# Reordering value tiles, one query and four gate blocks in a hybrid attention and RWKV decoder step

## The chip, the cores and the metric

The kernel runs on the 8 cores of one Trainium2 chip, as one program on every core with other data. Each core computes 128 of the 1024 prompt positions (and two positions before them, which the convolution needs) and one of the eight sample rows. The cores exchange nothing. The metric is the device time of the slowest core in microseconds; lower is better. TensorE (PE) multiplies, VectorE (DVE), ScalarE (ACT) and GpSimd (POOL) work on its results, and SyncE (SP) issues most transfers. Each engine works through its own instructions in order and waits on semaphores.

## The reference, cut to what matters

```python
xn = rms_norm(x, g1);  proj = xn @ w_in
q, k, v, pr, g_att, g_rwkv = split(proj)
q, k = rms_norm(q), rms_norm(k)              # per head of 64
o_att = merged(dilated attention of 3 groups of 4 heads: (window, dilation) = (128,1), (512,4), (2048,16))
# RWKV-7: per token t, 8 heads, state S of 64 x 64
S = S * w_t + (S @ -kk_t) (kk_t * a_t)^T + v_t k_t^T;   y_t = S @ r_t
merged = sigmoid(g_att) * (o_att @ w_attn_out) + sigmoid(g_rwkv) * (o_rwkv @ w_rwkv_out)
x = x + merged @ w_o
x = x + (silu(conv3(gate)) * conv3(val)) @ w_down,  [gate, val] = rms_norm(x, g2) @ w_up
```

## The kernel before, in words

The recurrence is computed by chunks of 128 positions, eight chunks, all heads. For each chunk a triangular system must be solved. Its 32 x 32 diagonal blocks are inverted by forward substitution, half of the heads on DVE (step "inv", lines 645 and 649) and half on POOL ("inv_pool"), and DVE then makes a transposed copy of the result ("invT", line 1477). SP stores both to DRAM (put_inverses, line 718) and loads them back chunk by chunk in another layout, with that chunk's triangle (ntc, line 736) and right sides (line 737): load_chunk, called as "solve" for chunks 0 and 1 and, for chunk i + 2, after the second half of step "Z" of chunk i. Per chunk PE then runs a chain of small steps: cross (line 2129), jt (2140), jx (2149), c64 (2158), j64 (2167), Z (2178), GC (2189, 2190), chain (2201). After most of them DVE copies the result out of PSUM and the next step needs the copy; ACT copies the result of Z.

Other projections stand between these steps. A query ("q", line 1851) and a gate ("ga", line 2116) are 8 matmuls each of 128 x 132, on one weight block straight from the ring wraw. A group of value tiles ("V", line 1991) needs two weight blocks, which are split into a high and a low part: ACT rounds the block (step "round", line 1126) and POOL subtracts (step "split", line 851); a tile is 24 matmuls of 128 x 256. Group 2 has 9 value tiles (coarse), group 1 has 6 (middle), group 0 has 3. Queries are normed: "kn" is a small product on PE, a square root on ACT, a reciprocal and a product on DVE (lines 1457, 1465), and the last of these frees the PSUM bank. Projections use four banks in turn and steps of the solve with the gates four others; the next user of a bank waits until the one four before it has been read.

The order is one list, STEPS; each engine walks through it and does its share of each step. The list BLOCKS gives the order of the weight blocks of 512 KB. They go through a ring of four: function weights issues the load of block n on SP only when block n - 4 has been used, and SP waits there. "ahead" asks for the blocks up to four after the one named. In BLOCKS the two value blocks of group 1 stand behind the last query (28 and 29) and gates 0 and 1 follow (30 and 31).

Around the change the list before reads: queries 0 to 2; rest of the inverse on DVE; invT with the stores; 9 coarse tiles; rounding of block 28; queries 3 to 5; solve (chunks 0, 1); rounding of block 29; gates 0 and 1; then middle tile, cross 0, middle tile, jt and jx 0, middle tile, cross 1, c64 0, middle tile, jt and jx 1, j64 0, middle tile, Z 0, last middle tile, c64 1, GC 0, gate 2, j64 1, cross 2, gate 3, jt and jx 2, gate 4, first tile of group 0, Z 1, and so on to cross 3, the single-row scores (line 2012), the heads, the merge and the feed-forward part (lines 2303 and 2313).

Of the kernel before, what the change touches and what calls it, by code (L numbers as in the profile page):

```python
# [39 lines left out]
G, H = 3, 4  # L40
# [30 lines left out]
def pieces_of(b):  # L71

    if b[0] in ("la", "k", "v"):
        return [(342 * p, 342) for p in range(3)]
    if b[0] in ("r", "gl"):
        return [(R0, RWN)]
    if b[0] == "K":
        g = b[1]
        return [(f, K_PIECES[g]) for f in range(K_FROM[g], T, K_PIECES[g])]
    if b[0] == "q":  # L80
        return [(O0, W)]
    return []
# [6 lines left out]
STEPS = [("norm",), ("la",), ("lora", 0, 0), ("squares", 0), ("third",), ("gl",), ("lora", 0, 1)]  # L89
# [10 lines left out]
KEYS = [("K", g, c, p) for g in range(G) for c in range(2) for p in range(len(pieces_of(("K", g, c))))]  # L100
NORMED = KEYS + [("q", j) for j in range(2 * G)]
# [3 lines left out]
def normed(steps, lag=2):  # L105

    out = []
    for n, x in enumerate(steps):
        out += [x] + ([("kn", NORMED.index(steps[n - lag]))] if n >= lag else [])
    return out + [("kn", NORMED.index(x)) for x in steps[-lag:]]  # L110


def tiles_of(g):

    return [("V", g, t) for t in range(8 - TILE0[g] + 1)]
# [14 lines left out]
    if _x == ("K", 2, 1, 0):  # L130
        STEPS += _inv_pool[:12]
STEPS += [("split", 2), ("round", 2, 1), ("round", 2, 0)] + _inv_pool[12:]
for _x in normed(NORMED[len(KEYS):len(KEYS) + 3]):
    STEPS += [_x] + ([_inv.pop(0), _inv.pop(0)] if _x[0] == "kn" else [])
STEPS += _inv + [("invT",)] + tiles_of(2) + [("split", 1), ("round", 1, 1), ("clear",)]
GATES = [("ga", n) for n in range(2 * KD)]
STEPS += normed(NORMED[len(KEYS) + 3:]) + [("solve",), ("round", 1, 0)] + GATES[:2] + [("prepare",), ("solve2",), ("gains",)]


_v1, _v0 = tiles_of(1), tiles_of(0)  # L140
STEPS += [_v1[0], ("cross", 0), _v1[1], ("jt", 0), ("jx", 0), _v1[2], ("cross", 1), ("c64", 0), _v1[3], ("jt", 1), ("jx", 1),
          ("j64", 0), _v1[4], ("Z", 0), _v1[5], ("c64", 1), ("split", 0), ("round", 0, 1), ("round", 0, 0), ("GC", 0), GATES[2], ("j64", 1), ("chain", 0),
          ("cross", 2), GATES[3], ("jt", 2), ("jx", 2), GATES[4], _v0[0]]
STEPS += [("Z", 1), ("c64", 2), _v0[1], ("GC", 1), ("j64", 2), _v0[2], ("attend",), ("chain", 1), ("cross", 3), ("ssc",), GATES[5],
          ("jt", 3), ("jx", 3), ("single_exp",)]
STEPS += [("smp", 0), ("Z", 2), ("c64", 3), GATES[6], ("smp", 1), ("GC", 2), ("spt",), ("j64", 3), GATES[12], ("chain", 2), ("cross", 4),
# [14 lines left out]
LAG = 2  # L161

UNNORMED = 2
V_AFTER = {("q", 1): 2, ("q", 5): 1, ("ga", 2): 0}


def blocks_of(step):
    if step[0] == "la":
        return list(FIRST_BLOCKS)
    if step in V_AFTER:  # L170
        return [step, ("V", V_AFTER[step], 1), ("V", V_AFTER[step], 0)]
    if step[0] in ("gl", "r", "q", "ga"):
# [24 lines left out]
B_AT = {b: n for n, b in enumerate(BLOCKS)}  # L197
# [181 lines left out]
class Tally:  # L379
# [21 lines left out]
    def loaded(self, name, key=0):  # L401
        return self.mark(name, key, 16)

    def at(self, name, key=0):
        if self.known is None:
            return self.sem(name), 1
        return self.sem(name), self.known[name, key]
# [11 lines left out]
def build(nc, ins, outs, tally, ctx):  # L419
# [181 lines left out]
    def w_ready(b):  # L601
        return ("w1_lo" if b in FIRST_BLOCKS else "w_lo"), b
# [24 lines left out]
    def block_used(b):  # L627

        if b[0] in ("ga",):
            return "unit", b  # L630
        if b[0] == "ro":
            return "ro_out", 2 * b[1] + 1
        if b[0] == "ao":
            return "unit", ("ao", 4 * b[1] + 3)
        if b[0] in ("wo", "up", "dn"):
            return "late", b
        return "proj", last_piece(b)
# [22 lines left out]
    def _(sp):  # L660
        next_block = [0]

        def weights(upto):

            while next_block[0] < min(upto, NB):
                n = next_block[0]
                if n >= NR:
                    b = BLOCKS[n - NR]
                    if b[0] in SPLIT:
                        sp.wait_ge(*at(*w_ready(b)))  # L670
                    else:
                        sp.wait_ge(*at(*block_used(b)))
                sp.dma_start(wraw[:, n % NR], ins["wst"][n].rearrange("p (k c) -> p k c", k=KD))\
                    .then_inc(*loaded(f"w_loaded{n % NR}", n))
                next_block[0] += 1
# [33 lines left out]
                             blk_d[4 * s:4 * s + 4].rearrange("a q i j k -> (a q i) (j k)")).then_inc(*loaded("blk_loaded"))  # L709

        def put_inverses():
            weights(B_AT["q", 2 * G - 1] + 2)
            sp.wait_ge(*at("inv_step", BL - 2))
            sp.wait_ge(*at("inv_step_pool", BL - 2))
            for a, t in enumerate((inv, blk)):
                if a:
                    sp.wait_ge(*at("inverted"))
                sp.dma_start(tb_d[a].rearrange("(s h) q i j k -> (h q i) s (j k)", s=2),
                             t[:].rearrange("p s j k -> p s (j k)")).then_inc(*loaded("tb_stored"))
# [94 lines left out]
        def end():  # L814
# [3 lines left out]
            for m_, ns in enumerate(BANKS_Y):  # L818
# [7 lines left out]
             "pb": products_b, "K": lambda g, c, p: ahead(("K", g, c)), "q": lambda j: ahead(("q", j)),  # L826
             "early": lambda: ahead(("K", 1, 0)), "ao": lambda n: ahead(("ao", n // 4)),
             "split": operands, "solve": solve, "solve2": solve2, "attend": attend, "invT": put_inverses, "Z": solved, "GC": maps, "ga": lambda n: ahead(("ga", n)),
             "merge": merge, "wo": wo, "norm2": norm2, "ffn": ffn, "end": end})

# [1615 lines left out]
```

## Time and profile before

| | |
|---|---|
| median of 3 runs | 702.6 us (702.35 to 702.64) |
| profiled execution, its time | 702.37 us |
| its span, slowest core (7) | 700.6 us |
| spans of the eight cores | 689.8 to 700.6 us |
| PE busy | 651.5 us (93% of the span) |
| DVE, ACT, POOL busy | 371.9, 237.3, 110.7 us |

A page of the profile counts busy time by engine, draws the span in 40 slices and follows the chain of work that ended last. In a timeline a row is start, duration, engine, line, operation with its output and inputs, and the count of instructions; a bracket at its end is the idle time of that engine before it and what ended it. The trace is of core 7 unless another is named.

### The profile page before, as it was taken

To read this page: it belongs to the slowest core of one execution; us is meant where nothing else is said; L and a number is where in the kernel's file an instruction comes from. 1 tells how busy PE (TensorE), PEld (TensorE's weight loads), DVE (VectorE), ACT (ScalarE), POOL (GpSimd) and SP (SyncE) were. 2 spreads that over 40 slices of the span, in tenths; PEclk is the share of its full clock that TensorE was granted. 3 is DMA by queue.
4 is the path that set the end of the run, shared out by engine and by line. 5 is a ranking of instruction groups with operands and counts; after the bars stand their busy time and mean duration, and the time that the engine had idled before them with its cause. 6 is when DMAs were issued, how large, how long until landed. Compare 5 with 4: busy or idle time off the path is not lost.

```text
span 700.6 us, 14413 instructions; the slowest of 8 cores (689.8 to 700.6 us)
## 1 busy us (share of the span) xinstructions
PE 651.5 (93%) x5971; PEld 595.5 (85%) x5971; DVE 371.9 (53%) x693; ACT 237.3 (34%) x536; POOL 110.7 (16%) x170
## 2 busy tenths in 40 slices
PE   4999999999998999895799999999999899999898
PEld 3789989989987898794798686888798899999897
DVE  0992854647458559899123353466646444222223
ACT  4546436424443222312112130333343034333332
POOL 0001301201107145582402000000000000000000
PEclk9999999999999999998699999599999999999999
DMA  8801265352252261405938924313312888778776
GB/s 259 260 8 32 61 170 154 94 158 74 91 163 64 71 215 32 150 3 188 216 104 218 272 51 131 88 37 117 118 61 91 267 268 286 270 270 276 256 269 211
DMA packets 79547, 107.27 MB, mean 153 GB/s; under 512 B 28759, under 2 KB 58906, under 8 KB 79418
## 3 DMA queue, kind: packets, MB, share of 16 engines
q1 hardware_dynamic: 60644, 94.78, 44.4%
q10 hardware_dynamic: 18838, 11.57, 5.4%
q8 instruction: 48, 0.79, 0.5%
q14 instruction: 17, 0.14, 0.1%
HBM read 92.03 MB, written 17.71 MB: 157 GB/s over the span
## 4 chain that ended last, share of the span: by engine, by line
PE 66%; DVE 17%; DMA 10%; issue 3%; SPq 2%; ACT 1%; POOL 0%; DVEq 0%; POOLq 0%; ACTq 0%
PE bank L1836 14%; PE bank L2303 9%; DMA wraw<-in_wst 6%; PE bank L2313 4%; PE bank L2116 3%; DVE krt L1457 3%; PE bank L1991 2%; PE bank L2178 2%; DVE inv L649 2%; DMA ntc<-nq 2%; PE bank L1940 2%; PE bank L2283 2%; PE bank L2090 2%; DVE itmp L645 2%; PE bank L1930 2%
## 5 line engine op out<-in xcount | busy, mean ns | idle before, releaser
L1836 PE MATMUL bank<-xhi,whi 128*128 128x342 f32 (+2 forms) x312 | 102.7, 329 | 6.8 <-DVE xlo L1287 3.3
L1836 PE MATMUL bank<-xhi,wlo 128*128 128x342 f32 (+2 forms) x312 | 99.7, 320 | 0.0
L1836 PE MATMUL bank<-xlo,whi 128*128 128x342 f32 (+2 forms) x312 | 99.6, 319 | 0.0
L2303 PE MATMUL bank<-xn,wraw 128*128 128x132 f32 x672 | 80.4, 277 | 2.5 <-DMA wraw<-in_wst 2.4
L2303 PEld LDWEIGHTS bank<-xn,wraw 128*128 128x128 f32 x672 | 77.4, 190 | 3.9 <-DMA wraw<-in_wst 3.6
L1836 PEld LDWEIGHTS bank<-xhi,whi 128*128 128x128 f32 x312 | 59.5, 191 | 13.5 <-issue 6.3
L1836 PEld LDWEIGHTS bank<-xlo,whi 128*128 128x128 f32 x312 | 59.4, 190 | 0.4
L1836 PEld LDWEIGHTS bank<-xhi,wlo 128*128 128x128 f32 x312 | 59.4, 190 | 0.0
L909 POOL COPY uo<-ug 128x5 f32<-128x5 f32 x44 | 8.3, 188 | 308.1 <-ACT ug L1237 308.1
L851 POOL TENSOR_TENSOR wlo<-wraw,whi 128x1024 fp32r<-128x1024 f32 x18 | 45.4, 2526 | 59.2 <-ACT whi L1126 58.2
L1784 DVE SCALAR_TENSOR_TENSOR cv<-ug,par,cv 128x131 f32<-128x131 f32 x44 | 15.6, 355 | 72.8 <-ACT cv L1241 72.4
L2313 PE MATMUL bank<-hh__149,wraw 128*128 128x131 f32 x352 | 43.1, 276 | 2.5 <-issue 2.5
L2116 PE MATMUL bank<-xown,wraw 128*128 128x132 f32 x256 | 36.0, 300 | 9.1 <-DMA wraw<-in_wst 9.1
L2313 PEld LDWEIGHTS bank<-hh__149,wraw 128*128 128x128 f32 x352 | 40.9, 189 | 3.4 <-issue 3.3
L2116 PEld LDWEIGHTS bank<-xown,wraw 128*128 128x128 f32 x256 | 33.6, 208 | 9.9 <-issue 9.3
L1457 DVE RECIPROCAL krt<-krt 128x342 f32<-128x342 f32 (+3 forms) x18 | 31.7, 1762 | 13.0 <-ACT krt L1146 13.0
L1235 ACT ACTIVATE ug<-bank 128x130 f32<-128x130 f32 x44 | 12.2, 278 | 74.5 <-PE bank L2303 70.1
L849 POOL TENSOR_SCALAR whi<-wraw 128x1024 fp32r<-128x1024 f32 x12 | 14.8, 1233 | 140.2 <-PE bank L1836 132.9
L1991 PE MATMUL bank<-whi,xhi 128*128 128x256 f32 x120 | 35.8, 298 | 0.4 <-POOL wlo L851 0.4
L1991 PE MATMUL bank<-whi,xlo 128*128 128x256 f32 x120 | 34.7, 289 | 0.0
L1991 PE MATMUL bank<-wlo,xhi 128*128 128x256 f32 x120 | 34.6, 288 | 0.0
L1192 ACT ACTIVATE cols<-bank 128x512 f32<-128x512 f32 x16 | 9.4, 598 | 57.1 <-PE bank L2178 57.1
(338 smaller groups left out, 1308.0 us busy)
## 6 DMA issues: line engine op xcount, KB each, us to landing
wraw<-in_wst SPq DMA_DIRECT2D x128, 512.0 KB, 5.0
xraw<-in_xp SPq DMA_DIRECT2D x6, 684.0 KB, 10.9
nq<-nts ACTq DMA_DIRECT2D x16, 256.0 KB, 3.2
rd<-rst ACTq DMA_DIRECT2D x4, 1024.0 KB, 5.5
ntc<-nq SPq DMA_DIRECT2D x8, 512.0 KB, 4.8
cols<-rd SPq DMA_DIRECT2D x8, 512.0 KB, 5.9
bd_<-bst ACTq DMA_DIRECT2D x4, 512.0 KB, 4.3
bb<-bd_ SPq DMA_DIRECT2D x8, 256.0 KB, 6.2
```

The lines of the kernel that those rows point to most:

```text
L645: TT(part, blk[:, half, j, j + 1:BL].unsqueeze(2).broadcast_to(shape), inv[:, half, j, 0:j + 1].unsqueeze(1).broadcast_to(shape), ALU.mult ...
L649: TT(rows, rows, part, ALU.add).then_inc(*mark(step_done, j))
L849: nc.gpsimd.tensor_scalar(hi, raw, 1.0, 0.0, ALU.mult, ALU.add).then_inc(*mark("w_hi", b))
L851: nc.gpsimd.tensor_tensor(lo, raw, hi.bitcast(F32), ALU.subtract)\
L1457: nc.vector.reciprocal(r, r).then_inc(*mark("k_rstd", n))
L1784: STT(c, u[:, 1:1 + UC], par1("cw1", n), c, ALU.mult, ALU.add).then_inc(*mark("tap1", n))
L1836: last = MM(bank[n % 4][:, 0:w], w_[a][:, k], xp[c][:, k, first:first + w], start=(k == 0 and (a, c) == (0, 0)), stop=(k == KD - 1 and a = ...
L1930: last = MM(outs_[hh][:, j * P:(j + 1) * P], left[f[hh], chunk(i)], cp[f[hh], chunk(i)], start=True, stop=True)
L1991: last = MM(bank[n % 4][0:rows, 0:H * HD], left, wp[a][:, :, k], start=(k == 0 and (a, b) == (0, 0)), stop=(k == KD - 1 and a == 1))
L2116: last = MM(out[:, 0:W], wraw[:, B_AT[b] % NR, k], xown[:, k, 2:RWN], start=(k == 0), stop=(k == KD - 1))
L2303: last = MM(bank[n % 4][:, 0:W], wraw[:, B_AT[b] % NR, k], (xg if n < UNNORMED else xn2)[:, k], start=(k == 0), stop=(k == KD - 1))
L2313: last = MM(bank[4 + n // 3][:, n % 3 * UC:(n % 3 + 1) * UC], wraw[:, B_AT[b] % NR, n], hh_[:, k % 2], start=(k == 0 and n % 3 == 0), stop ...
```

## The change

```diff
@@ -130,17 +130,17 @@
     if _x == ("K", 2, 1, 0):
         STEPS += _inv_pool[:12]
 STEPS += [("split", 2), ("round", 2, 1), ("round", 2, 0)] + _inv_pool[12:]
-for _x in normed(NORMED[len(KEYS):len(KEYS) + 3]):
+for _x in normed(NORMED[len(KEYS):len(KEYS) + 4]):
     STEPS += [_x] + ([_inv.pop(0), _inv.pop(0)] if _x[0] == "kn" else [])
 STEPS += _inv + [("invT",)] + tiles_of(2) + [("split", 1), ("round", 1, 1), ("clear",)]
 GATES = [("ga", n) for n in range(2 * KD)]
-STEPS += normed(NORMED[len(KEYS) + 3:]) + [("solve",), ("round", 1, 0)] + GATES[:2] + [("prepare",), ("solve2",), ("gains",)]
-
-
-_v1, _v0 = tiles_of(1), tiles_of(0)
-STEPS += [_v1[0], ("cross", 0), _v1[1], ("jt", 0), ("jx", 0), _v1[2], ("cross", 1), ("c64", 0), _v1[3], ("jt", 1), ("jx", 1),
-          ("j64", 0), _v1[4], ("Z", 0), _v1[5], ("c64", 1), ("split", 0), ("round", 0, 1), ("round", 0, 0), ("GC", 0), GATES[2], ("j64", 1), ("chain", 0),
-          ("cross", 2), GATES[3], ("jt", 2), ("jx", 2), GATES[4], _v0[0]]
+STEPS += [("round", 1, 0)] + normed(NORMED[len(KEYS) + 4:]) + [("solve",)] + tiles_of(1) + [("prepare",), ("solve2",), ("gains",)]
+
+
+_v0 = tiles_of(0)
+STEPS += [("cross", 0), GATES[0], ("jt", 0), ("jx", 0), GATES[1], ("cross", 1), ("c64", 0), GATES[2], ("jt", 1), ("jx", 1),
+          ("j64", 0), GATES[3], ("Z", 0), ("c64", 1), ("split", 0), ("round", 0, 1), ("round", 0, 0), ("GC", 0), ("j64", 1), ("chain", 0),
+          ("cross", 2), ("jt", 2), ("jx", 2), GATES[4], _v0[0]]
@@ -161,7 +161,7 @@
-V_AFTER = {("q", 1): 2, ("q", 5): 1, ("ga", 2): 0}
+V_AFTER = {("q", 1): 2, ("q", 5): 1, ("ga", 3): 0}
@@ -709,7 +709,7 @@
         def put_inverses():
-            weights(B_AT["q", 2 * G - 1] + 2)
+            weights(B_AT["V", 1, 0] + 1)
```

Query 3 is projected before the coarse tiles, on the bank that the fourth coarse tile then takes. The six middle tiles run in one stretch behind queries 4 and 5, both of their blocks rounded behind the coarse tiles. Block 29 is asked for before the stores of the inverses and not behind them. Gates 0 to 3 stand where middle tiles stood between cross 0 and Z 0, one each; no projection stands any more between Z 0 and j64 1, nor between cross 2 and jt 2. Gate 3 changes places with the blocks of group 0 in BLOCKS (it is block 33 now). What is computed is the same, and no instruction is added or taken away on PE, DVE, ACT or POOL.

## Rows read from the trace of the kernel before

**Rows 1.** Page: header, clock granted by slice (tenths), and the chain that ended last.

```profile
span 700.6 us, 14413 instructions; the slowest of 8 cores (689.8 to 700.6 us)
...
PEclk9999999999999999998699999599999999999999
...
PE 66%; DVE 17%; DMA 10%; issue 3%; SPq 2%; ACT 1%; POOL 0%; DVEq 0%; POOLq 0%; ACTq 0%
```

**Rows 2.** Timeline of PE: the four waits for transfers between 324 and 398 us.

```profile
333.61 5.76 PE L2116 MATMUL bank<-xown,wraw 128*128 128x132 f32 x32 [9.11 <-DMA wraw<-in_wst]
...
345.21 1.07 PE L2129 MATMUL bank<-ti,ntc 32*32 32x32 f32 x32 [3.00 <-DMA ntc<-nq]
...
375.93 0.69 PE L2129 MATMUL bank<-ti,ntc 32*32 32x32 f32 x32 [0.68 <-DMA ntc<-nq]
...
397.73 0.69 PE L2129 MATMUL bank<-ti,ntc 32*32 32x32 f32 x32 [1.44 <-DMA ntc<-nq]
```

**Rows 3.** Windows: stretch, length, busy by engine, granted clock, DMA share, GB/s.

```profile
348.00:351.00 3.00, 3.00 (x16) 3.00 (x15) 0.00 (x0) 0.00 (x0) 0.00 (x0) 0.50 1.03 285
...
399.00:402.00 3.00, 3.00 (x5) 0.45 (x4) 0.87 (x2) 0.00 (x0) 0.00 (x0) 0.50 1.14 320
```

**Rows 4.** Timeline of the transfers that SP issues: first issue of chunks 0, 2 and 3.

```profile
336.25 0.36 SPq L732 DMA_DIRECT2D ti<-tbd  x1
...
367.29 0.33 SPq L732 DMA_DIRECT2D ti<-tbd  x1
...
387.52 0.43 SPq L732 DMA_DIRECT2D ti<-tbd  x1
```

**Rows 5.** Timeline of ACT: a coarse tile, the last coarse tile and rounding, a middle tile.

```profile
298.16 0.39 ACT L1153 ACTIVATE vv<-bank 128x256 f32<-128x256 f32 x1 [2.46 <-PE bank L1991]
...
317.99 0.37 ACT L1155 ACTIVATE vtail<-bank 6x256 f32<-6x256 f32 x1 [2.42 <-PE bank L1991]
318.27 1.04 ACT L1126 ACTIVATE whi<-wraw 128x1024 fp32r<-128x1024 f32 x1
...
351.57 0.38 ACT L1153 ACTIVATE vv<-bank 128x256 f32<-128x256 f32 x1 [8.94 <-PE bank L1991]
```

**Rows 6.** Timeline of POOL: the low parts of blocks 28 and 29.

```profile
319.48 2.36 POOL L851 TENSOR_TENSOR wlo<-wraw,whi 128x1024 fp32r<-128x1024 f32 x1 [2.31 <-ACT whi L1126]
333.43 2.35 POOL L851 TENSOR_TENSOR wlo<-wraw,whi 128x1024 fp32r<-128x1024 f32 x1 [11.60 <-ACT whi L1126]
```

**Rows 7.** Timeline of DVE: a query normed, end of the inverse, stores landed, a solve copy.

```profile
299.25 0.96 DVE L1457 RECIPROCAL krt<-krt 128x132 f32<-128x132 f32 x1
300.25 0.35 DVE L1465 SCALAR_TENSOR_TENSOR qn<-bank,par,krt 128x132 f32<-128x132 f32 x1
...
302.52 0.78 DVE L649 TENSOR_TENSOR inv<-inv,itmp 128x252 f32<-128x252 f32 x1
...
319.56 2.35 DVE L649 TENSOR_TENSOR inv<-inv,itmp 128x60 f32<-128x60 f32 x1
...
322.40 2.18 DVE L1477 COPY blk<-inv 128x2048 f32<-128x2048 f32 x1
...
331.41 0.91 DVE L1501 MEMSET ti<- 64x1024 f32 x1 [0.63 <-DMA tbd<-blk]
...
376.72 0.86 DVE L1623 COPY cols<-bank 32x256 f32<-32x256 f32 x2
```

**Rows 8.** Timeline of PE: c64 1, gate 2 and j64 1 behind Z 0; Z 1.

```profile
369.91 1.14 PE L2158 MATMUL bank<-ti,ntc 64*64 64x64 f32 x16
...
372.11 2.07 PE L2116 MATMUL bank<-xown,wraw 128*128 128x132 f32 x16
...
374.11 1.14 PE L2167 MATMUL bank<-cols 64*64 64x64 f32 x16
...
384.35 1.95 PE L2178 MATMUL bank<-cols 128*128 128x128 f32 x16
```

**Rows 9.** Timeline of PE on core 4: cross 3.

```profile
403.77 1.06 PE L2129 MATMUL bank<-ti,ntc 32*32 32x32 f32 x32 [6.41 <-DMA ntc<-nq]
```

## Prediction, made before the changed kernel was run

> **What bounds the kernel now.** I read the page's header first, then the clock by slice and the chain [rows 1]: PE carries 66% of the chain, so the question is where PE stands still or runs slowly near the change. The clock line has its only low digits in the 19th and 20th slice (315 to 350 us) and in the 26th (438 to 455 us). In the timeline of PE between 324 and 398 us four waits are for transfers [rows 2]: 9.11 us for gate 0's block, and 3.00, 0.68 and 1.44 us for cross 0, 2 and 3. Together 14.2 us.
>
> The long waits cost twice. Windows behind them show the granted clock at 0.50, the lower level of 1.2 GHz, while PE is fully busy [rows 3]. Against rows at 2.4 GHz: gates 0 and 1 took 5.76 us, while one takes 2.0 (372.11 to 374.11), so 1.7 lost [rows 2, 8]; cross 0 took 1.07 where cross 2 took 0.69, 0.4 lost [rows 2]; the tile behind it ran from 346.3 to 351.57, 5.3 us, where a tile is due every 2.85 (0.39 + 2.46), 2.4 lost [rows 2, 5]; the scores behind cross 3 ran at 0.50 over the whole row of 399 to 402 and a little beside it, half of that, 1.7, lost [rows 3]. Together 6.2 us. So 20.4 us of this stretch are waits and their echo.
>
> Why the first two waits are there: the inverse ends on DVE at 322.40, its copy at 324.58 [rows 7]; SP issues block 29 and the gates only behind both stores. Block 29 is rounded late, POOL ends its low part at 335.78 [rows 6], and because the ring holds SP until then, chunk 0 begins at 336.25 [rows 4]. The stores had landed at 331.4 [rows 7].
>
> **The change, part by part.** *Query 3 ahead of the coarse tiles.* From the end of the coarse tiles to the first wait (317.99 to 324.50) PE has three queries and three norm products, 2.2 us each [rows 2, 5]; one of them only moves. But the fourth coarse tile takes its bank and must wait until DVE has normed it. In the trace query 2 is normed at 300.60, four pieces of the inverse follow until 303.30, and a norming takes 1.35 us (299.25 to 300.60), so query 3's bank comes free at 304.65 [rows 7]. The second coarse tile ended at 298.16 [rows 5], the third began there; moved by 2.2 it is due at 300.35 and waits for query 2's bank until 300.6, the fourth is due at 303.45 and waits until 304.65. New wait: 1.5 us. The coarse tiles so end at T = 317.99 + 2.2 + 1.5 = 321.7.
>
> *Both middle blocks rounded behind the coarse tiles.* Block 29 loads during the coarse tiles, since the ring only wants query 3 used. Behind T come ACT's rounding and POOL's low part: POOL starts 1.5 us after the tile's end (317.99 to 319.48) and needs 2.36 for each block [rows 5, 6], so T + 6.2. PE has two queries with their norm products meanwhile, to T + 4.3. New wait: 1.9 us, in place of the 9.11. The middle tiles then run for 6 x 2.85 = 17.1 us, T + 23.3 = 345.0.
>
> *Chunk 0 and the stores.* DVE gets query 3's norming into its inverse (+1.35), but loses one long row: a product on 60 elements took 2.35 us where one on 252 took 0.78, while POOL ran a 2.36 us low part [rows 6, 7]. In the new order POOL's low part comes at T + 1.5 = 323.2, when the inverse has ended (322.4 + 1.35 - 2.1 = 321.6; the 2.1 is an estimate from 2.35 less a share of 0.78). The stores then land no later than before, 331.4. SP's ring loads before "solve" (gates 0 to 3) wait for the low part of block 29 at T + 6.2 = 327.9, ahead of the stores' landing. Chunk 0 so begins near 331.5 to 332.5 (the memset of ti, 0.91, stands in between [rows 7]), not 336.25. From first issue to cross it took 8.96 us (336.25 to 345.21 [rows 2, 4]): ready at 341.5, three us before PE. The wait of 3.00 goes. If the stores came 3 us later, it would come back by as much.
>
> *Gates as fillers.* Between cross 0 and Z 0 each DVE copy (0.86, [rows 7]) is covered by a gate of 2.0 us as it was by a tile. I add nothing: a gate alone cost its 2.0 in the trace as well [rows 8].
>
> *Behind Z 0.* Chunk 2 is asked for when Z 0 ends. Before, that was 367.27, and cross 2 started at 375.93, 8.65 us later [rows 2, 4]. PE filled it with the last middle tile, c64 1, GC 0, gate 2 and j64 1. Tile and gate are now ahead of Z 0. What is left: c64 1 to j64 1, 369.91 to 375.25, less the gate's 2.0 [rows 8] = 3.3 us. So PE waits 5.3 us before cross 2, where it waited 0.7. Then jt 2 needs DVE's copy of cross 2 with no gate in front: 0.86 + 0.1 = 0.95 us new. At most, if the transfers of chunk 2 take as long as chunk 3's, 10.2 us (387.52 to 397.73 [rows 4]), the wait is 6.9; the least is some 4.5, if the transfers gain from SP's being idle before.
>
> *Cross 3.* Chunk 3 was issued 1.2 us after Z 1's end (386.30 to 387.52 [rows 4, 8]), with the masks' issues ahead of it on SP. In the new order "split 0" comes right behind Z 0 with the blocks' rounding next, so the masks go out earlier against Z 0, and SP is free when Z 1 ends. Chunk 3 then takes 8.65 us, while PE has 10.0 us of work there (386.3 to 397.73 less 1.44). The wait of 1.44 goes.
>
> *The clock.* The 5.3 us wait is like those behind which the rows show the lower level; I charge 2.2 us (half of the 4 to 6 us at 0.50 behind a wait of 3.00 [rows 2, 3], less the wait for jt 2 in it). Behind 1.9 us (middle tiles) I charge 1.7 as behind 1.44 [rows 2, 3]; it may be zero, as with 0.68.
>
> **The sum.** Waits: 14.2 - (1.5 + 1.9 + 5.3 + 0.95) = 4.6. Clock: 6.2 - (2.2 + 1.7) = 2.3. Gain 6.9 us, of which the 1.44 and 1.7 at cross 3 come last. Behind that the order is the old one and PE is the bound, so I pass it on whole. 702.4 (the profiled execution, 1.8 above its span) less 6.9 is 695.5; the median is 0.2 above that execution: 695.7.
>
> The Trainium skill, "SBUF — State Buffer", section "Who interferes with whom", says that DVE work with two inputs in SBUF, or a DVE copy in a two-port mode, and a POOL operation that reads SBUF shut each other out for a whole instruction, whichever came first. The pair of rows of 2.35 and 2.36 us agrees. It speaks against the change at one place, told as a rival below (the copy).
>
> **Rivals.** *Better (691.5 to 694).* The clock holds through the 1.9 us wait and chunk 2 lands early: 1.7 + 0.8 more, 693.2. Core 7's low stretch in the 26th slice has nothing to do with the change and may fall elsewhere. 12%.
>
> *The copy meets the low part.* DVE's transposed copy takes 2.18 us [rows 7] and by the sum ends at 323.8, just after POOL could start at 323.2. If it holds POOL off for all of its 2.18 us, the middle tiles start that much later: 697.9; with the clock behind a wait of 4.1 us some 1.3 more (3.0 in place of 1.7), 699. For: one such row in this trace. Against: by the sum they overlap by less than 1 us. 8%.
>
> *Half the gain (698 to 701).* Chunk 2 takes chunk 3's 10.2 us and the lower clock stays on through gate 4 and the tile behind it (6.9 in place of 5.3, and 2 us more): 699.3. For: a gate's block is asked for right before Z 0 and moves with chunk 2. 8%.
>
> *No change.* The end is set by the last stage on some core: the spans go from 689.8 to 700.6 [rows 1], far wider than the differences at cross 3, so the slowest core may be one that the change helps less: 702. 6%.
>
> *Slower.* Chunk 2 comes as late as chunk 3 on core 4, where cross 3 waited 6.41 us [rows 9] although 10 us of work lay ahead of it: 16.4 us from Z to cross. That is 7.8 us more than the 8.65, with 1 to 2 us of clock: 704.5. It decides once chunk 2 needs over 15.5 us. For: nothing covers chunk 2 now. Against: on core 4 the masks were in front of chunk 3, and here they stand behind chunk 2. 6%.
>
> **How the numbers follow.** The forecast of 694 to 698 has 60%, so 695.7 is the time. The range takes in the half gain, the copy and most of the better case: 692.0 to 701.0. Some 0.2%, 1.4 us, is what a measurement of this kernel can tell. Faster: 60 + 12 + 8 + 8 = 88%; same 6%; slower 6%.
>
> **What would show it.** Right: no wait for gate 0's block; middle tiles in one stretch from about 328, behind a wait of 1 to 2 us for POOL; chunk 0 issued near 332; cross 0 and cross 3 with no wait; one wait of about 5 us before cross 2, with the clock at 0.50 behind it; Z 0 some 6 us earlier than 367.3 (345.0 and 15.5 of steps and gates). Wrong: cross 0 still waiting (the stores or the ring held SP), a wait before cross 2 under 3 or over 8 us, or a feed-forward part that grows by what the solve gained.

## The result and the profile after

The changed kernel takes 695.05 us (median of 4 runs, 691.5 to 695.66) against 702.62 on the same chip: ratio 0.9863 on record, 95% interval 0.9826 to 0.9901 (the two medians divide to 0.989, which lies inside it). The forecast was 695.7. In some executions of either kernel the cores of one die show a lower granted clock (0.94 beside 0.98, for example) and the time is a few per cent longer; the comparisons below leave these out. The profiled execution took 691.5 us, 1.8 above its span. First its page: header, clock by slice, chain; they answer to [rows 1].

```profile
span 689.7 us, 14413 instructions; the slowest of 8 cores (682.7 to 689.7 us)
...
PEclk9999999999999999999997999999999999999999
...
PE 69%; DVE 12%; DMA 11%; SPq 3%; issue 3%; ACT 1%; POOL 0%; DVEq 0%; POOLq 0%; ACTq 0%
```

Of the low places in the clock line one is left, in the 22nd slice (362 to 379 us). The page is core 1's, now the slowest; core 7, on which the rows of before stand but for rows 9, has a span of 683.7. To compare like with like, the rows below are core 7's. Its query 0 starts 1.1 us later than before (284.21 against 283.11), so 1.1 comes off each start before it is set against a row of before.

The timeline of PE on core 7; these answer to [rows 2] and the first of [rows 8]. (A row shows only what lies in the window asked for: the first is a part of query 3, which takes 2.07 us in all.)

```profile
292.45 0.72 PE L1851 MATMUL bank<-xown,wraw 128*128 128x132 f32 x4 [0.51 <-DVE kT L1465]
...
301.83 0.35 PE L1991 MATMUL bank<-whi,xhi 128*128 128x256 f32 x1 [0.49 <-DVE qn L1465]
...
305.80 0.35 PE L1991 MATMUL bank<-whi,xhi 128*128 128x256 f32 x1 [0.90 <-DVE qn L1465]
...
329.22 0.39 PE L1991 MATMUL bank<-whi,xhi 128*128 128x256 f32 x1 [1.65 <-POOL wlo L851]
...
346.36 0.69 PE L2129 MATMUL bank<-ti,ntc 32*32 32x32 f32 x32
...
369.67 1.07 PE L2129 MATMUL bank<-ti,ntc 32*32 32x32 f32 x32 [4.74 <-DMA ntc<-nq]
371.78 0.87 PE L2140 MATMUL bank<-cols,cols 64*32 64x32 f32 x13 [1.05 <-DVE cols L1623]
373.42 3.17 PE L2116 MATMUL bank<-xown,wraw 128*128 128x132 f32 x16
...
391.15 0.69 PE L2129 MATMUL bank<-ti,ntc 32*32 32x32 f32 x32
```

The 9.11 and the 3.00 us are gone; cross 0 (346.36) and cross 3 (391.15) start without a wait, on every core. In their place stand the forecast waits: two of the coarse tiles for query 2's and 3's banks, the middle tiles for POOL, cross 2 for chunk 2, jt 2 for DVE's copy. Windows of the same core (stretch, length, busy time of PE, of its weight loads, of DVE, ACT and POOL, each with its count, then granted clock, DMA share, GB/s) show what the clock does behind the last three; they answer to [rows 3].

```profile
329.20:332.20 3.00, 2.98 (x25) 2.98 (x26) 1.53 (x5) 0.00 (x0) 2.92 (x13) 1.00 0.94 318
...
369.90:372.90 3.00, 1.95 (x65) 1.85 (x63) 0.90 (x3) 0.00 (x0) 0.00 (x0) 0.50 0.99 348
373.00:375.70 2.70, 2.70 (x29) 2.64 (x25) 1.10 (x3) 0.00 (x0) 0.00 (x0) 0.50 1.16 202
376.00:379.00 3.00, 3.00 (x28) 3.00 (x27) 0.00 (x0) 0.28 (x1) 0.00 (x0) 1.00 1.02 263
392.00:395.00 3.00, 3.00 (x8) 0.65 (x7) 2.69 (x8) 0.00 (x0) 0.00 (x0) 1.00 0.82 244
```

The clock is at 0.50 (1.2 GHz) only behind cross 2's wait; behind the middle tiles' it stays at 1.00 on this core, and the single-row scores (392 on) run at 2.4 GHz throughout.

SP's first issues of chunks 0, 2 and 3 [rows 4], then DVE's last products and copy [rows 7] and POOL's low parts [rows 6], all of core 7:

```profile
332.30 0.33 SPq L732 DMA_DIRECT2D ti<-tbd  x1
...
361.69 0.33 SPq L732 DMA_DIRECT2D ti<-tbd  x1
...
381.26 0.34 SPq L732 DMA_DIRECT2D ti<-tbd  x1
```

```profile
321.13 0.22 DVE L649 TENSOR_TENSOR inv<-inv,itmp 128x60 f32<-128x60 f32 x1
...
321.84 2.27 DVE L1477 COPY blk<-inv 128x2048 f32<-128x2048 f32 x1
```

```profile
324.50 4.66 POOL L851 TENSOR_TENSOR wlo<-wraw,whi 128x1024 fp32r<-128x1024 f32 x2 [6.12 <-ACT whi L1126]
```

The row of 60 elements that took 2.35 us now takes 0.22. Chunk 0 is asked for 5.1 us earlier against query 0, chunk 2 (the end of Z 0) 6.7 earlier.

For the whole I cut each core's time in three: from query 0 to the first single-row score (line 2012), from there to w_o (line 2283), and from there to the end. Medians over the eight cores of the profiled executions, before and after: 116.55 and 108.94; 149.26 and 145.79; 144.84 and 145.31. So 7.6 us are won ahead of the scores and 3.5 behind them. In windows of 1 us I also summed what the clock withheld (length times one less the granted clock): in the middle part 4.83 before and 0.98 after, in the median. Each core's middle part less what it withheld has a median of 143.4 to 144.4 us in all twelve profiles of this study, so the 3.5 are clock alone. Of what is withheld there, 1.7 in the median before, and nothing on any core after, lies right behind cross 3 (from 3 us ahead of the first score to 12 us behind it). The rest lies farther on, at places that differ from core to core; that the change took it away is not shown.

### The profile page after: what moved, and what is told of

Its sections match the earlier page's. It is cut to its first block, busy times and chain, and to the rows that moved or that the text cites. A ratio compares the mean times of both kernels' runs of the same rounds, so it can differ in the third digit from the quotient of the medians.

```text
span 689.7 us, 14413 instructions; the slowest of 8 cores (682.7 to 689.7 us)
## 1 busy us (share of the span) xinstructions
PE 645.0 (94%) x5971; PEld 591.6 (86%) x5971; DVE 370.6 (54%) x693; ACT 237.0 (34%) x536; POOL 110.7 (16%) x170
## 4 chain that ended last, share of the span: by engine, by line
PE 69%; DVE 12%; DMA 11%; SPq 3%; issue 3%; ACT 1%; POOL 0%; DVEq 0%; POOLq 0%; ACTq 0%
PE bank L1836 13%; PE bank L2303 10%; PE bank L1991 6%; PE bank L2313 5%; DMA wraw<-in_wst 5%; PE bank L2116 3%; DMA ntc<-nq 3%; DVE krt L1457 2%; PE bank L2283 2%; PE bank L2178 2%; PE bank L1940 2%; PE bank L2090 2%; PE bank L1851 2%; PE bank L1930 2%; PE bank L1922 2%
## 5 line engine op out<-in xcount | busy, mean ns | idle before, releaser
L1836 PE MATMUL bank<-xhi,whi 128*128 128x342 f32 (+2 forms) x312 | 103.7, 332 | 7.2 <-POOL wlo L851 2.6
L849 POOL TENSOR_SCALAR whi<-wraw 128x1024 fp32r<-128x1024 f32 x12 | 14.8, 1236 | 144.6 <-PE bank L1836 137.4
L1991 PE MATMUL bank<-whi,xhi 128*128 128x256 f32 x120 | 34.3, 286 | 3.0 <-POOL wlo L851 1.6
```

The source lines that it names most:

```text
L849: nc.gpsimd.tensor_scalar(hi, raw, 1.0, 0.0, ALU.mult, ALU.add).then_inc(*mark("w_hi", b))
L1836: last = MM(bank[n % 4][:, 0:w], w_[a][:, k], xp[c][:, k, first:first + w], start=(k == 0 and (a, c) == (0, 0)), stop=(k == KD - 1 and a = ...
L1991: last = MM(bank[n % 4][0:rows, 0:H * HD], left, wp[a][:, :, k], start=(k == 0 and (a, b) == (0, 0)), stop=(k == KD - 1 and a == 1))
```

## The experiments

Theory: early block 29 with query 3 ahead removes gate 0's wait and opens the way for the chunks; the new order keeps cross 3 and the scores free and costs a wait at cross 2. Rival: one half alone makes the gain. "Spans" below are means over the eight cores and the runs compared, each less that of the kernel before on the same chip (695.3 to 696.7 us). That mean is steadier than the slowest core, for a reason that comes at the end.

| kernel | query 0 to scores, us | spans, us | ratio of the times, 95% |
|---|---|---|---|
| before | 116.55 | 0 | 1 |
| changed, once more | 109.15 | -9.8 | 0.9862 (0.9823 to 0.9900) |
| early block 29 and query 3, old order | 109.66 | -5.8 | 0.9908 (0.9869 to 0.9948) |
| new order alone | 118.7 | +0.7 | 1.0022 (0.9993 to 1.0052) |
| changed, query 3 back | 114.25 | -4.6 | 0.9940 (0.9902 to 0.9978) |
| changed, a tile and a gate behind Z 0 | 104.98 | -12.0 | 0.9878 (0.9807 to 0.9950) |
| changed, PE kept busy ahead of cross 2 | 108.6 | -7.6 | 0.9881 (0.9845 to 0.9918) |
| changed, new fillers, masks early | 107.8 | -9.6 | 0.9858 (0.9824 to 0.9891) |
| the same, head masks late | 103.7 | -14.8 | 0.9794 (0.9756 to 0.9832) |
| changed, gate in the single-row values | 109.1 | -8.6 | 0.9854 (0.9819 to 0.9889) |
| head masks late and that gate | 104.75 | -15.2 | 0.9782 (0.9751 to 0.9813) |

### The changed kernel once more

> The changed kernel once more, beside the runs that follow, so that all have one chip. Theory (the gain is made ahead of the scores, and what is left of the spread is low clock behind them): from query 0 to the single-row scores 108 to 110 us in the median of the cores, from the scores to w_o 144 us plus what the clock loses there, ratio to the kernel before 0.983 to 0.989. Rival (part of the gain was the luck of one chip): ratio 0.990 or more.

Measured as the theory said: 109.15 us, a time of 696.0 us against 705.5, ratio 0.9862. The gain is no luck of one chip.

### Early block 29 and query 3, old order

```diff
-STEPS += [("round", 1, 0)] + normed(NORMED[len(KEYS) + 4:]) + [("solve",)] + tiles_of(1) + [("prepare",), ("solve2",), ("gains",)]
+STEPS += [("round", 1, 0)] + normed(NORMED[len(KEYS) + 4:]) + [("solve",)] + GATES[:2] + [("prepare",), ("solve2",), ("gains",)]
```

This is set against the changed kernel; from cross 0 to the first tile of group 0 it has the list of before, its V_AFTER with it.

> One half of the change alone: query 3 ahead of the coarse tiles and block 29 asked for ahead of the stores and rounded at once, with tiles and gates in the old order. My theory (both halves are needed): gate 0 still waits for its block, which is asked for behind the stores, some 5 us, and cross 0 waits 2 to 4 us because only one tile stands in front of it; cross 2 waits under 1.5 us. From query 0 to the scores the median core takes 113 to 115 us (116.6 before, 108.9 with the change), and the time is 699 to 701 us. Rival (the early block carries the gain): 109 us and 695 us.

Measured: 109.66 us, where the rival put it. The time is 697.2 us against 704.9 of the kernel before on that chip, ratio 0.9908: nearer to the rival's (695 of 702.6 is 0.989) than to the theory's (699 to 701 is 0.995 to 0.998). So this half alone makes the whole gain ahead of the scores and 5.8 of the 9.8 us in the spans, and that it pays only with the other half was wrong. The waits are there in part: gate 0 waits 4.0 to 6.4 us over the cores, cross 0 at most 1.6 (expected 2 to 4), cross 3 up to 4.0 on six of eight. The timeline of PE on core 0 and a window behind cross 3:

```profile
334.01 0.78 PE L2116 MATMUL bank<-xown,wraw 128*128 128x132 f32 x2 [5.00 <-DMA wraw<-in_wst]
...
394.52 1.06 PE L2129 MATMUL bank<-ti,ntc 32*32 32x32 f32 x32 [2.84 <-DMA ntc<-nq]
```

```profile
395.50:398.50 3.00, 3.00 (x7) 0.54 (x5) 0.85 (x2) 0.00 (x0) 0.00 (x0) 0.50 0.79 190
```

Ahead of the scores the two halves trade wait for wait: gate 0's 4 to 6 us here, cross 2's 4 to 6 in the changed kernel. Behind them they differ: from the scores to w_o it is 149.2 us here and 145.8 in the changed kernel, and the clock withholds 5.0 us against 1.0. Of these, 1.7 in the median lie right behind cross 3, where the changed kernel loses nothing on any core: that is what the order is shown to add, beside 0.5 ahead of the scores. The rest of the 4 us in the spans is low clock farther on, and the next run, which has the new order, loses 3.4 there too, so whether the order has a part in it stays open.

### The new order alone

```diff
-for _x in normed(NORMED[len(KEYS):len(KEYS) + 4]):
+for _x in normed(NORMED[len(KEYS):len(KEYS) + 3]):
-STEPS += [("round", 1, 0)] + normed(NORMED[len(KEYS) + 4:]) + [("solve",)] + tiles_of(1) + [("prepare",), ("solve2",), ("gains",)]
+STEPS += normed(NORMED[len(KEYS) + 3:]) + [("solve",), ("round", 1, 0)] + tiles_of(1) + [("prepare",), ("solve2",), ("gains",)]
-            weights(B_AT["V", 1, 0] + 1)
+            weights(B_AT["q", 2 * G - 1] + 2)
```

> The other half alone: tiles and gates in the new order, but query 3 behind the coarse tiles and block 29 asked for behind the stores as before. My theory: the middle tiles wait some 11 us for block 29 and its rounding, with the lower clock behind it, and cross 2 waits 4 to 6 us; query 0 to the scores 118 to 121 us, time 702 to 706 us, no better than before. Rival (the order carries the gain, the block is late anyway): 109 to 111 us, 695 to 697 us.

Measured much as the theory said: the middle tiles wait 10.0 to 12.7 us, cross 2 waits 3.7 to 6.4, and the stretch is 2 us longer than before. The time, 707.5 against 704.9, lies above the 702 to 706 expected; the ratio's interval holds 1. The order needs block 29 early.

### Query 3 behind the coarse tiles again

The diff is the last one without its last two lines: block 29 is still asked for ahead of the stores.

> The changed kernel with query 3 behind the coarse tiles again; block 29 is still asked for ahead of the stores, but its place in the ring is query 3's, so it can't be loaded before that query is used. Theory (query 3 ahead pays only through the ring): the waits of 0.5 and 0.9 us of the coarse tiles go, the middle tiles start at 329 to 331 as before, behind a wait of 4 to 6 us for POOL's low part in place of 1.7, with the clock at 0.50 behind it; the stretch from query 0 to the scores is 109.5 to 112 us in the median, 1 to 3 us more than the changed kernel's 109. Rival (the move of query 3 costs more than it brings): without the two waits and with less wait for POOL the stretch is 105 to 107 us.

Measured: 114.25 us, worse than either side expected; the middle tiles wait 7.3 to 7.7 us. Four views of core 7 (PE, DVE, POOL, ACT) say why:

```profile
331.91 0.58 PE L1991 MATMUL bank<-whi,xhi 128*128 128x256 f32 x1 [7.68 <-POOL wlo L851]
```

```profile
319.29 2.34 DVE L649 TENSOR_TENSOR inv<-inv,itmp 128x60 f32<-128x60 f32 x1
...
326.63 0.92 DVE L1457 RECIPROCAL krt<-krt 128x132 f32<-128x132 f32 x1
```

```profile
319.20 2.35 POOL L851 TENSOR_TENSOR wlo<-wraw,whi 128x1024 fp32r<-128x1024 f32 x1 [2.31 <-ACT whi L1126]
```

```profile
328.03 0.37 ACT L1146 ACTIVATE krt<-bank,eps 128x132 f32<-128x132 f32 x1 [3.89 <-DVE qn L1465]
328.30 1.05 ACT L1126 ACTIVATE whi<-wraw 128x1024 fp32r<-128x1024 f32 x1
```

ACT rounds block 29 only at 328.30, behind the root of the last query, which waits 3.89 us for DVE's norming, which stands behind the end of the inverse, its copy and the zeroing on DVE. My expectation had looked at the ring alone. The block itself was there long before: SP asked for it as soon as query 3 had been used, and it landed 3.1 us later, at 322.6 (SP's timeline, and the landing of that one issue):

```profile
319.50 0.33 SPq L673 DMA_DIRECT2D wraw<-in_wst  x1
DMA to landing us min/median/max: 3.1/3.1/3.1
```

Rounded on landing (1.05 us, and 2.34 for the low part) it would have been ready near 326, some 2 us behind the 324.2 at which PE's wait began. By this estimate the ring's share of the 7.68 us is about 2, and the 5.7 from 322.6 to 328.3 are ACT's order. The place of the rounding in the list, ahead of the queries' roots, is a part of the change that I had not priced, and it carries most of what this run takes back. Query 3 behind the tiles with an earlier rounding was not run, so what query 3's move is worth by itself stays open. The old pair of rows is back as well: 2.34 us for 60 elements on DVE beside 2.35 on POOL. By the Trainium skill, "SBUF — State Buffer", section "Who interferes with whom", a DVE instruction with two inputs in SBUF and a POOL instruction that reads SBUF lock each other out; the runs agree, with 2.34 and 2.35 us where they meet and 0.22 where the low part comes later.

### A tile and a gate behind Z 0

```diff
-STEPS += [("cross", 0), GATES[0], ("jt", 0), ("jx", 0), GATES[1], ("cross", 1), ("c64", 0), GATES[2], ("jt", 1), ("jx", 1),
-          ("j64", 0), GATES[3], ("Z", 0), ("c64", 1), ("split", 0), ("round", 0, 1), ("round", 0, 0), ("GC", 0), ("j64", 1), ("chain", 0),
+STEPS += [("cross", 0), GATES[0], ("jt", 0), ("jx", 0), GATES[1], ("cross", 1), ("c64", 0), ("jt", 1), ("jx", 1),
+          ("j64", 0), GATES[2], ("Z", 0), _v1[5], ("c64", 1), ("split", 0), ("round", 0, 1), ("round", 0, 0), ("GC", 0), GATES[3], ("j64", 1), ("chain", 0),
```

> The change, with the last middle tile and gate 3 put back behind Z 0, where the change left PE waiting for chunk 2. My theory (the new wait before cross 2 and its low clock are the price of the change, some 4.7 + 2.5 us): the wait falls under 1.5 us, no lower clock behind it, query 0 to the scores 102 to 104 us, time 688 to 691 us. Rival (something else is as late: the rounding of group 0's blocks, the masks or chunk 3): the wait turns up before the first tile of group 0 or before cross 3, 106 to 109 us, 693 to 696 us.

Measured: 104.98 us, spans 12.0 below. The wait at cross 2 is gone (0 to 0.6), so it was for want of work. Left are 1.2 to 1.9 us at jt 2, since two products of chain 0 come ahead of the copy on DVE, and 1.5 to 4.1 at cross 3 on six cores, as SP issues the masks (6.60 us for the last two, core 3) ahead of chunk 3. The time, 697.7 against 704.9 (ratio 0.9878), doesn't show the 4 us that the stretch gained over the changed kernel: two cores lost 10 us to the clock behind the scores (below).

### PE kept busy ahead of cross 2

```diff
+            if i == 2:
+                for n in range(32):
+                    MM(out[:, 0:W], C("ident"), xown[:, n % KD, 2:RWN], start=True, stop=True)
             pe.wait_ge(*at(f"tb_loaded{i % 2}", i))
```

> The change, with 32 matmuls of 128 x 132 that nobody reads (4.0 us) put into PE's wait before cross 2. My theory (half of the low clock's time there is lost, 2.5 us, and the wait itself stays): cross 2 starts at the same time, the granted clock stays at 1.0 behind it, query 0 to the scores 106 to 107 us, time 692 to 693 us. Rival (the clock there costs nothing because DVE's copies set the pace, or it falls all the same): 108.5 to 109.5 us, 695 us.

Timeline of PE and windows, core 3:

```profile
369.41 7.47 PE L2127 MATMUL bank<-xown,cst 128*128 128x132 f32 x64
376.80 0.69 PE L2132 MATMUL bank<-ti,ntc 32*32 32x32 f32 x32
...
379.56 2.07 PE L2116 MATMUL bank<-xown,wraw 128*128 128x132 f32 x16
```

```profile
373.00:376.00 3.00, 3.00 (x29) 3.00 (x28) 0.14 (x1) 0.00 (x0) 0.00 (x0) 1.00 1.01 278
377.50:380.50 3.00, 1.95 (x56) 1.94 (x57) 2.05 (x5) 0.00 (x0) 0.00 (x0) 1.00 0.97 276
```

The clock holds, at cross 2 on all eight cores. From cross 2 to the end of gate 4 it is 4.8 us (376.80 to 381.63) where the changed kernel needs 6.9 (369.67 to 376.59, core 7): the low clock costs 2.1 us here, forecast 2.2. The stretch didn't shrink to the expected 106 to 107, since my filler ran 7.47 us where the wait was some 4.8: 2.7 too long, about what the clock gave back. The time, 697.3, is no better either.

### New fillers, masks early, and head masks late

```diff
+STEPS += [("cross", 0), GATES[0], ("jt", 0), ("jx", 0), GATES[1], ("masks",), ("cross", 1), ("c64", 0), ("jt", 1), ("jx", 1),
+          ("j64", 0), GATES[2], ("Z", 0), GATES[3], ("c64", 1), ("split", 0), ("round", 0, 1), ("round", 0, 0), ("GC", 0), GATES[4], ("j64", 1), ("chain", 0),
+          ("cross", 2), _v0[0], ("jt", 2), ("jx", 2)]
-V_AFTER = {("q", 1): 2, ("q", 5): 1, ("ga", 3): 0}
+V_AFTER = {("q", 1): 2, ("q", 5): 1, ("ga", 2): 0}
```

Step "masks" issues on SP what "split 0" issued behind the blocks of group 0.

> The changed kernel with other fillers: gate 2 in front of Z 0, gates 3 and 4 and the first tile of group 0 between Z 0 and jt 2, and the masks asked for between gate 1 and cross 1, so that they stand in front of no chunk. Theory (a projection's work only has to lie behind Z 0 instead of ahead of it, and SP has to be free when Z 1 ends): the waits at cross 2 (4.7), jt 2 (1.0) and cross 3 all go, and with them the low clock behind cross 2 (2.5): 108.9 less 7.5, 100.5 to 102.5 us from query 0 to the scores; mean span of the cores 6.5 to 8 us below the changed kernel's; the slowest core 688 to 693 us. Rival (the transfers take from each other): the masks hold up gate blocks or chunk 2, waits of 2 to 4 us turn up at gates 2 to 4 or at cross 2, 104 to 107 us, no better than the filler alone (105).

The rival came: 107.8 us. SP and PE on core 1:

```profile
357.29 4.03 SPq L779 DMA_DIRECT2D cols<-in_mmask  x2
361.36 1.41 SPq L673 DMA_DIRECT2D wraw<-in_wst  x1
```

```profile
369.07 1.22 PE L2117 MATMUL bank<-xown,wraw 128*128 128x132 f32 x4 [3.31 <-DMA wraw<-in_wst]
```

SP asks for gate 4's block only behind the head masks, and gate 4 waits, 2.3 to 4.6 us over the cores. So one more edit, the head masks behind the last value tile:

```diff
-STEPS += [("Z", 1), ("c64", 2), _v0[1], ("GC", 1), ("j64", 2), _v0[2], ("attend",), ("chain", 1), ("cross", 3), ("ssc",), GATES[5],
+STEPS += [("Z", 1), ("c64", 2), _v0[1], ("GC", 1), ("j64", 2), _v0[2], ("attend",), ("mmask",), ("chain", 1), ("cross", 3), ("ssc",), GATES[5],
```

> The kernel before this one (gate 2 in front of Z 0, gates 3 and 4 and the first tile of group 0 between Z 0 and jt 2) with one more edit: the masks of the four heads (two issues that held SP for 4.03 us on core 1, in front of gate 4's block) are asked for behind the last value tile, and only the single-row masks stay between gate 1 and cross 1. Theory (the wait of 3.3 to 4.6 us for gate 4's block and the low clock behind it came from these masks): gate 4 waits under 1 us, nothing behind Z 0 waits over 1 us, the clock stays at 1.00, and from query 0 to the scores it is 107.7 less 3.9 less 2.5, 100.5 to 102.5 us in the median; mean span of the cores 680 to 682 us, the slowest 688 to 692, ratio 0.975 to 0.981. Rival (chunk 2's own transfers and the gate blocks hold each other up): gate 4 or cross 2 still waits 2 to 4 us with the clock at 0.50 behind it, 105 to 107 us, the same mean span as the changed kernel's 686 to 687.

```profile
367.17 2.07 PE L2119 MATMUL bank<-xown,wraw 128*128 128x132 f32 x16
371.32 0.69 PE L2132 MATMUL bank<-ti,ntc 32*32 32x32 f32 x32 [1.02 <-DMA ntc<-nq]
...
389.51 0.69 PE L2132 MATMUL bank<-ti,ntc 32*32 32x32 f32 x32
```

(PE, core 1.) Gate 4 waits at most 1.1 us, cross 2 0.3 to 2.6, cross 3 not at all; 103.7 us, spans 14.8 below, 687.5 us against 702.7. On core 1 the block of gate 4 is asked for 2.3 us earlier against query 0 than with the masks ahead of it, and it lands 5.4 us after its issue in place of 7.6: the masks cost by their place in the queue and by their transfers alike. The ratio is 0.9794 against the changed kernel's 0.9862; the intervals overlap by a little (0.9756 to 0.9832 and 0.9823 to 0.9900), while the spans are 5 us apart. So it is faster than the kernel before, and by the spans than the changed one too, a us or two short of what the theory expected in the stretch: cross 2 still waits on every core, with low clock behind it on six.

### A gate in the single-row values

```diff
-("smp", 2), ("spv",), ("jt", 4), ("jx", 4)]
+("smp", 2), ("spv0",), GATES[13], ("spv",), ("jt", 4), ("jx", 4)]
```

"spv0" is the first 10 of the 21 products of "spv"; gate 14 takes gate 13's old place.

> The changed kernel with gate 13 moved into the middle of the single-row values (42 matmuls of 12 columns, 9.3 us in one piece); nothing else. Two of the eight cores of one kernel, three of another and core 7 of the kernel before show the clock at 0.50 for 20.5 us (10.2 us lost) from 10.7 to 11 us behind the start of these values, with PE busy throughout, and that core is then the slowest. Theory (the long row of narrow matmuls brings it down): with a gate in the middle no core shows the 20 us stretch; scores to w_o at most 149 us on every core, the slowest core 3 to 6 us earlier, 689 to 692 us. Rival (it falls on some cores whatever stands there): one to three of the eight cores show it as before, 695 us and the same mean span. The end of the chain has one gate less to cover the variance: at most 2 us later.

> The same with gate 13 in the middle of the single-row values as well. Theory (the 20 us stretch at 0.50 needs the values in one piece): no core shows it, at most 5.1 us lost to the clock between 426 and 466 us on any core, and the slowest core comes 3 to 5 us before that of the kernel without it. Rival (the gate only moves the fall): one or more cores with 10 us lost there, the slowest core within 2 us of the other.

The slow stretch in question, windows on core 4 of the changed kernel run once more, and core 3 with the gate:

```profile
420.00:430.00 10.00, 10.00 (x84) 5.60 (x83) 1.92 (x6) 0.28 (x1) 0.00 (x0) 1.00 0.53 185
434.00:454.00 20.00, 20.00 (x115) 16.68 (x114) 8.93 (x14) 6.37 (x8) 0.00 (x0) 0.50 0.29 80
456.00:459.00 3.00, 2.86 (x53) 2.78 (x53) 1.49 (x4) 0.33 (x1) 0.00 (x0) 1.00 0.02 5
```

```profile
430.00:440.00 10.00, 10.00 (x41) 6.98 (x40) 4.79 (x5) 2.19 (x3) 0.00 (x0) 0.52 0.03 5
```

Without the gate 10 of 80 core profiles lose 10 us there, with it none of 16, the worst 5.1 (the second window is of such a core); on the changed kernel with the gate the part from the scores to w_o takes 149.8 us at most, where at most 149 were expected. But at that rate none of 16 would come by chance about one time in eight, and the times are the same with and without (0.9854 against 0.9862; 0.9782 against 0.9794). This stays open.

## Why the prediction was right, and where it was not

The time (695.05 against 695.7) and the places were right; some terms were not.

- *Query 3 ahead, T.* Forecast: new waits of 1.5 us; measured 0.49 and 0.90. Query 3's own 0.51, for the bank of a key, was not in the sum. The last coarse tile comes 3.9 us later against query 0 (forecast 3.7).
- *Middle blocks.* Forecast 1.9 us; measured 1.65. The copy and POOL's low part don't meet (324.11 and 324.50), so that rival fell, by 0.4 us.
- *The clock behind that wait.* Here the sum missed: it charged 1.7 us, as behind the 1.44 of [rows 2]. The wait is 1.65 to 1.66 us on all eight cores; four of them lose 1.7 behind it, four, core 7 among them, nothing. The trace of before already held both cases. There core 1's cross 3 waited 1.40 us, hardly less than core 7's 1.44, and the scores behind it ran at 1.00 (core 1, row and window below), so a full charge read from one core was too sure. The runs don't show what decides it.

```profile
396.67 0.69 PE L2129 MATMUL bank<-ti,ntc 32*32 32x32 f32 x32 [1.40 <-DMA ntc<-nq]
397.00:400.00 3.00, 3.00 (x30) 0.91 (x23) 1.84 (x4) 0.00 (x0) 0.00 (x0) 1.00 1.15 337
```

- *Chunk 0.* Forecast 331.5 to 332.5; measured 331.2 in the time of before. No wait at cross 0, Z 0 6.7 us earlier (forecast some 6).
- *Cross 2.* Forecast 5.3 us; measured 4.74, within the bounds given (4.5 to 6.9) and sized 0.6 too high, since from chunk 2's first issue to cross 2 it took 7.98 us (361.69 to 369.67) in place of 8.65; over the cores the wait is 4.2 to 5.8. Clock 2.2, measured 2.1. jt 2: 0.95, measured 1.05.
- *Cross 3.* There is no wait and no low clock behind it, as forecast. The run with the old order shows both again, on six cores.
- *Passed on whole.* Ahead of the scores the ledger comes to 5.2 us without the 1.7 in the scores; measured 7.6 (115.2 to 107.6 on core 7 as well). Of the missing 2.4, 1.7 are the clock of the middle tiles and 0.6 the wait at cross 2. Behind, 3.5 in place of 1.7: the 1.7 behind cross 3 came as forecast, the rest is low clock farther on. There core 7 of before had lost 10.2 us at 436 to 457 us, which the prediction set aside as apart from the change and did not count. In this profile of the changed kernel no core lost as much; run once more, one did.
- *Luck.* That the time came within 0.7 us of the forecast is in part luck. The two stretches up to w_o fell by 11 us in the median, where 6.9 were forecast, and the time, which is the slowest core's, by 7.6 in the first comparison; in the second it fell by 9.5 (705.5 to 696.0), and the spans by 9.8.

## What to carry to other kernels

A projection that stands between two steps of a dependent chain is worth what it covers: six tiles moved in front of the chain took away one wait and left another bare where the next transfer begins. So count, for each transfer, the work that is left between its issue and its use, and look at what is ahead of its issue in the same queue: with the head masks there the stretch was 4 us longer, about what the filler had won. An order to be moved has to be followed on every engine that walks it: one rounding behind the queries' roots on ACT kept PE waiting some 5.7 us by the estimate above, though its block had landed. Where the slowest of eight cores is the metric and the clock falls on some of them, compare spans of all cores, or a stretch: a gain of 4 us there can look like none in the time.

## What was not expected

The clock also falls where PE has no wait at all. In 10 of 80 core profiles without the gate it stood at 0.50 for some 20 us, from about 11 us behind the start of the single-row values, with PE busy for 20.00 of 20.00 us, and cost 10.2 us; ahead of it PE had run narrow matmuls (42 of 12 columns, 9.3 us) at 1.00 and without a gap. What brings it on is not shown. Which core it meets changes, and in five of the six profiles that have it the slowest core is one of these: cores 1 and 5 of the kernel with a tile and a gate behind Z 0 had 154.7 us from the scores to w_o where the others had 145.3 to 149.0.
